# A two-layer hybrid decoder on one core: the indexer's head products as four row tiles of 32 rows, and eight transposes moved behind the first half of a weight unit

## The chip, the cores and the metric

The kernel runs on one core of a Trainium2 chip. The time is that of the device, in microseconds, from repeated executions; one further execution was profiled, and all rows below come from it. The engines of a core run side by side, each through its own queue in order, and meet at semaphores: TensorE (PE in the profile, its weight loads PEld), VectorE (DVE), ScalarE (ACT), GpSimd (POOL) and SyncE (SP), which issues nearly all DMAs.

## What is computed

The reference is a trunk of two layers on 256 tokens of width 1024, in float32. Each layer adds a block of four token mixers and then a mixture of 32 experts. The part that is edited belongs to the first mixer, sparse attention whose keys are chosen by an indexer with four heads of width 32 that share one key:

```python
iq = apply_rope(iq.reshape(B, S, IDX_HEADS, IDX_DIM), cos_i, sin_i)   # 4 heads of 32
ik = apply_rope(ik[:, :, None, :], cos_i, sin_i)[:, :, 0]             # one key of 32
...
rel = jax.nn.relu(jnp.einsum('bqhd,bsd->bqhs', iqb, ik))
score = jnp.einsum('bqh,bqhs->bqs', iwb, rel).astype(jnp.float32)
score = jnp.where(causal[None], score, -jnp.inf)
_, idx = lax.top_k(score, topk)
```

Queries come in two blocks of 128; the first sees 128 keys, the second 256. The scores only choose 64 keys for each query; the attention itself uses the other heads' queries and keys, which are rotated as well.

## The kernel before

**Weights in units.** The mixer's weights pass through a ring of nine slots of 1 MB in 36 units of two halves each. SyncE loads a unit when VectorE has emptied its slot (L1039). ScalarE writes the high part of each half into `split_hi` (`hi`, `hi_half`, L1161), VectorE the rest into `split_lo` (`lo`, `lo_half`, L1685), and TensorE forms three products for each pair of tiles (`three`, L490 to L494, called by `in_half` and `in_unit`). Four halves are split ahead; `hi_half(v)` waits until half v-4 has been used. A half of a unit such as number 6, in the layout called mixed, is 24 matmuls of 256 columns.

**Order on TensorE.** The order of all work is written out by hand, one list for each engine. After units 0 to 3 TensorE transposes the rotated indexer rows into bank 5 (L654; queries in columns 0 to 255, the key, repeated four times along the partitions, in 256 to 511). Then come units 4 and 5, and then the block that is edited (L658 to L674): eight head products (L665), a wait for the rotated rows and for the first Relu, eight transposes of the rotated attention rows `qkr` into banks 4 and 5 (L672). Units 6 and 7 follow, then the logits of the stick-breaking branch (`logits`, L587), which are products of 64 rows in two row tiles, each with a bank of its own.

**Head products.** The queries of head h lie in partitions 32h to 32h+31. The kernel before copies each head into its own block of `iqT`, a buffer [128, 4, 256] that is zero elsewhere, so that a product over all 128 rows gives that head alone. GpSimd clears `iqT` at the start of each layer (L1486, L1506, semaphore `first`), just ahead of three small loads that it issues itself (`layer_load`: normalisation gains and the spatial weights). ScalarE makes four copies of 32 partitions (L1247) and one of the key (L1248). The four products of the first query block go to bank 4, those of the second to banks 6 and 7.

**Behind the products.** ScalarE applies Relu to each block (L1253 into `zc`, L1255 into `sc`), then splits unit 7, and copies the transposed rows out (L1258, waits for `qk_T`). VectorE turns the Relu's output into scores (`index_score`, L1721) and searches the largest of them (`top_rounds`). GpSimd rotates the rows `idx` and `qkr` (L1517 to L1546).

**Elsewhere.** The same form that the change introduces, 32 rows and one bank for each of four tiles, is used at the end of each layer's experts (`scatter_expert`, L921).

Of the kernel before, what the change touches and what calls it, by code (L numbers as in the profile page):

```python
# [10 lines left out]
ACT = mybir.ActivationFunctionType  # L11
# [4 lines left out]
T = 256  # L16
DEPTH = 2
P = 128
TT = T // P
# [4 lines left out]
IH, ID = 4, 32  # L24
# [66 lines left out]
def down_name(e, l):  # L91
    return DOWNS[l][(e - 1) % RD] if e else "first"
# [5 lines left out]

PER_LAYER = dict(
    hi_done=2 * NU, lo_done=2 * NU, half_used=2 * NU, xn_act=2, tr_out=3, diag_ok=1, ir_mm=1, xT_mm=13, xT_hi=9, xT_lo=13,  # L100
    first=1, ws_T=1, ws_ready=1, block_out=22, rot_i=2, rot_a=2, idx_T=1, idx_out=1, rel_mm=2, rel_out=2,
    qk_T=1, qk_out=1, zc_mm=2, zc_out=2, zabs=4, zln=2, zarg=2, zexp=2, pT_mm=4, pT_out=4, pv_mm=4, y_out=4,
    conv_y=1, ln_var=1, ln_root=1, vn_dve=1, vn_done=1, sgu_mm=1, yb_done=1, yT_mm=3, yT_hi_out=4, yT_lo_out=4,
    la_mm=2, la_max=2, la_exp=2, gate_prod=8, gate_sum=6, mid_mm=2, wide_mm=4, x_mid=3,
# [7 lines left out]
def build(nc, x_in, positions, norm1_g, w_in, sgu_ln_g, sgu_ln_b, w_spatial, b_spatial, conv_w, w_branch,  # L112
          w_out, norm2_g, w_rg, b_rg, w_re, b_re, w_eg, w_eu, w_ed, norm_f_g, out):
    ctx = ExitStack()
    with ctx:
        def sb(name, shape, dt=F32):
            return ctx.enter_context(nc.sbuf_tensor(name, shape, dt))
# [19 lines left out]
        wide = sb("wide", [P, TT, D])  # L137
# [4 lines left out]
        br = sb("br", [P, 2, TT, 512])  # L142
# [32 lines left out]
        def att(k):  # L175
            return ring[:, (MRING * 2 + k) * HALF:(MRING * 2 + k + 1) * HALF]
        qkT_a = att(0).rearrange("p (m t) -> p m t", m=4)
        zc = att(1).rearrange("p (h s) -> p h s", h=NH)
        sc = att(2).rearrange("p (h s) -> p h s", h=NH)
# [1 line left out]
        uv = att(4).rearrange("p (t n) -> p t n", t=TT)  # L181
        vi = att(5)[:, 0:TT * 420].rearrange("p (t n) -> p t n", t=TT)

        iqT = br[:, 0, :, :].rearrange("p a n -> p (a n)").rearrange("p (h t) -> p h t", h=IH)
        qkT_c = br[:, 1, :, :].rearrange("p a n -> p (a n)").rearrange("p (m t) -> p m t", m=4)

        bdT = wide[:, 0, 0:512].rearrange("p (m t) -> p m t", m=2)
        ikT = wide[:, 0, 512:768]
        score_of = (mb[:, 0:P], mb[:, P:])
        cxT = tmpP[:, :, :].rearrange("p a n -> p (a n)").rearrange("p (m t) -> p m t", m=4)  # L190
        sig = qkr
# [23 lines left out]
        ps = ctx.enter_context(nc.psum_tensor("ps", [P, 8, 512], F32))  # L215


        def sem(name):
            return ctx.enter_context(nc.semaphore(name))
# [15 lines left out]
            sem("hi_done"), sem("lo_done"), sem("half_used"), sem("xn_act"))  # L235
        tr_out, diag_ok, ir_mm, gain_mm, gain_out = (
            sem("tr_out"), sem("diag_ok"), sem("ir_mm"), sem("gain_mm"), sem("gain_out"))
        xT_mm, xT_hi, xT_lo, first, ws_T = (
            sem("xT_mm"), sem("xT_hi"), sem("xT_lo"), sem("first"), sem("ws_T"))
        ws_ready, block_out, rot_i, rot_a, idx_T = (  # L240
            sem("ws_ready"), sem("block_out"), sem("rot_i"), sem("rot_a"), sem("idx_T"))
        idx_out, rel_mm, rel_out, qk_T, qk_out = (
            sem("idx_out"), sem("rel_mm"), sem("rel_out"), sem("qk_T"), sem("qk_out"))
# [34 lines left out]
        def layer_count(layer):  # L278

            return lambda s_, v: (s_, PER_LAYER[s_.name] * layer + v)  # L280
# [89 lines left out]
        def down_bank(e):  # L370
            return 5 * (1 - e % 2) if e >= LASTG else 5 + e % 2
# [97 lines left out]
        with nc.Block() as whole:  # L469

            @whole.tensor
            def _(pe):
# [7 lines left out]
                for l in range(DEPTH):  # L480
                    L = layer_count(l)
                    mm = nc.tensor.matmul
# [70 lines left out]
                    def in_unit(u, use, layout="natural"):  # L553
                        in_half(2 * u, use, layout)
                        in_half(2 * u + 1, use, layout)
# [93 lines left out]
                    for t in range(TT):  # L649
                        ins = mm(ps[:, 6, P * t:P * t + P], ones[:], diag[:, t, :], start=(t == 0), stop=True,  # L650
                                 skip_group_check=True)
# [5 lines left out]
                    in_unit(5, 2, "transposed")  # L657
                    pe.wait_ge(*L(idx_out, 1))  # L658
                    pe.wait_ge(*L(ws_ready, 1))
                    for t, b0 in ((0, 4), (1, 6)):  # L660
                        w = P * (t + 1)
                        for h in range(IH):
                            dst = ps[:, 4, P * h:P * h + P] if t == 0 else ps[:, 6 + h // 2,
                                                                             T * (h % 2):T * (h % 2) + T]
                            ins = mm(dst, iqT[:, h, P * t:P * t + P], ikT[:, 0:w], start=True, stop=True,  # L665
                                     skip_group_check=True)
                        ins.then_inc(rel_mm, 1)
                    pe.wait_ge(*L(rot_a, 2))
                    pe.wait_ge(*L(rel_out, 1))
                    for m in range(4):  # L670
                        for t in range(TT):
                            ins = nc.tensor.transpose(ps[:, 4 + m // 2, T * (m % 2) + P * t:T * (m % 2) + P * t + P],  # L672
                                                      qkr[:, t, P * m:P * m + P], ident[:])
                    ins.then_inc(qk_T, 1)  # L674
                    in_unit(6, 3, "mixed")
                    in_unit(7, 3, "mixed")
                    pe.wait_ge(*L(rel_out, 2))
                    emptied(2)
# [19 lines left out]
                    for g in range(NG):  # L698
                        ins = mm(ps[:, 6, P * g:P * g + P], wsT[:, g, :], vn[:, :, HD * g:HD * g + HD],
                                 start=(g == 0), stop=True, skip_group_check=True)  # L700
# [68 lines left out]
                    def last_product(k, hf, t):  # L769
                        return three(ps[:, 2 * hf + t, :], m_tile(3)(k, t), w_tile(2 * NU - 2 + k, 0, 512 * hf, 512),  # L770
                                     False, k == 1)
# [15 lines left out]
                    for k in range(2):  # L787
                        pe.wait_ge(*L(lo_done, 2 * NU - 1 + k))
                        for hf in range(2):
                            ins = last_product(k, hf, 0)  # L790
                    ins.then_inc(mid_mm, 1)
                    for k in range(2):
                        ins = last_product(k, 0, 1)
# [22 lines left out]
                       skip_group_check=True)  # L816
# [305 lines left out]
            def _(act):  # L1122
# [12 lines left out]
                for l in range(DEPTH):  # L1135
                    L = layer_count(l)
                    A = nc.scalar.activation
                    small = small_all[:, l, :]

                    def hi(u):  # L1140

                        hi_half(2 * u, l)
                        hi_half(2 * u + 1, l)
# [98 lines left out]
                    hi(5)  # L1242

                    act.wait_ge(*L(idx_T, 1))
                    act.wait_ge(*L(first, 1))
                    for h in range(IH):
                        A(iqT[ID * h:ID * h + ID, h, :], ps[ID * h:ID * h + ID, 5, 0:T], ACT.Copy)  # L1247
                    A(ikT, ps[:, 5, T:2 * T], ACT.Copy).then_inc(idx_out, 1)  # L1248
                    hi(6)
                    act.wait_ge(*L(half_used, 2 * LAST_UNIT[2] + 2))  # L1250
                    A(qkT_c[:, 0:2, :], bank(0), ACT.Copy).then_inc(block_out, 1)
                    act.wait_ge(*L(rel_mm, 1))
                    A(zc[:, 0:2, :], ps[:, 4, :], ACT.Relu).then_inc(rel_out, 1)  # L1253
                    act.wait_ge(*L(rel_mm, 2))
                    A(sc[:, :, :], ps[:, 6:8, :], ACT.Relu).then_inc(rel_out, 1)  # L1255
                    hi(7)
                    act.wait_ge(*L(qk_T, 1))
                    A(qkT_a, ps[:, 4:6, :], ACT.Copy).then_inc(qk_out, 1)  # L1258
# [2 lines left out]
                    for t in range(TT):  # L1261
                        ins = A(vc[:, t, :], ps[:, 2, BW * t:BW * t + BW], ACT.Copy, scale=ir[:, t:t + 1])
# [114 lines left out]
                    for e in range(NE):  # L1377
# [13 lines left out]
                        if e >= LASTG:  # L1391
                            ins = A(y_r[0:64, i, :], ps[0:64, down_bank(e), 0:256], ACT.Copy)
                        else:
                            for q in range(2):
                                ins = A(y_slots[g % 2][SLOTS * i:SLOTS * i + SLOTS, 256 * q:256 * q + 256],  # L1395
                                        ps[32 * q:32 * q + 32, down_bank(e), 0:256], ACT.Copy)
# [42 lines left out]
            def _(pool):  # L1439
# [22 lines left out]
                n = [2]  # L1462
# [11 lines left out]
                def layer_load(layer):  # L1474
                    for k, src in enumerate((sgu_ln_g, sgu_ln_b)):
                        pool.dma_start(lnp[:, k, :], src[layer].rearrange("(o n) -> o n", o=1)
                                       .broadcast_to([P, BW])).then_inc(layer_loaded, 16)
                    pool.dma_start(ws, w_spatial[layer].rearrange("g t s -> t g s")).then_inc(layer_loaded, 16)
# [4 lines left out]
                    pool.dma_start(wr[:, :, NG:], w_re[layer].rearrange("(c p) e -> p c e", c=C))\  # L1483
                        .then_inc(router_loaded, 16)

                nc.gpsimd.memset(iqT, 0.0).then_inc(first, 1)  # L1486
                layer_load(0)
                extra = pool.alloc_register("pool_extra_passes")
                pool.reg_mov(extra, 0)
# [4 lines left out]
                for l in range(DEPTH):  # L1494
                    L = layer_count(l)
                    if l > 0:
                        last = layer_count(l - 1)
                        pool.wait_ge(*last(down_mm, max(e for e in range(NE) if down_name(e, l - 1) == "lo0") + 1))
                        for v in range(2):
                            pool.wait_ge(*L(hi_done, v + 1))  # L1500
                            nc.gpsimd.tensor_tensor(half_view(split_lo[:, v, :], v), raw_half(v, l),
                                                    half_view(split_hi[:, v, :], v).bitcast(F32), ALU.subtract)\
                                .then_inc(lo_done, 1)
                        pool.wait_ge(x_out, l)
                        pool.wait_ge(*last(x_add, 4 * GROUPS))
                        nc.gpsimd.memset(iqT, 0.0).then_inc(first, 1)  # L1506
                        layer_load(l)

                    pool.wait_ge(*L(block_out, 1))
# [1 line left out]
                    for t in range(TT):  # L1511
                        src = vi[:, t, 256:416].rearrange("p (h s f) -> p h s f", h=H5, s=2)
                        full = vi[:, t, 256:416].rearrange("p (h f) -> p h f", h=H5)
                        a = tmpP[:, t, 0:160].rearrange("p (h f) -> p h f", h=H5)
# [19 lines left out]
                    for t in range(TT):  # L1534
                        src = uv[:, t, :].rearrange("p (h s f) -> p h s f", h=H8, s=2)
                        full = uv[:, t, :].rearrange("p (h f) -> p h f", h=H8)
                        a = tmpP[:, t, :].rearrange("p (h f) -> p h f", h=H8)
# [46 lines left out]
                    for g in range(GROUPS):  # L1584
# [3 lines left out]
                        for t in range(TT):  # L1588
                            ins = nc.gpsimd.tensor_tensor(by_slot(wpick[:, t, :]), by_slot(pick[:, t, :]),  # L1589
                                                          by_expert(wt[:, t, GE * g:GE * g + GE]), ALU.mult)  # L1590
# [632 lines left out]
```

## Time and profile before

| | us |
|---|---|
| median of three runs | 885.44 |
| lowest and highest | 884.88, 887.35 |
| span of the profiled execution, first to last instruction | 883.3 |

The profile gives no total time of its own for the profiled execution; its span lies 2.1 us under the median of the runs, which include what is around the span. The rows further down are from that execution. A line of the chain of waits says when a piece began, how long it held up the end, and what it was; a line of the timeline gives start, duration, engine, source line, operation and, in brackets, how long the engine stood idle before it and what released it. The durations in the timeline include the filling and emptying of TensorE's pipeline, so that neighbours overlap; the chain counts each moment once. Every float32 product shows as two records.

### The profile page before, as it was taken

The page shows a single profiled execution, that of the slowest core. Times are in us where ns is not written, and L with a number is a line of the kernel's source. Part 1 is how long each engine was busy: PE and PEld are TensorE (multiplying, and loading weights), DVE is VectorE, ACT ScalarE, POOL GpSimd, SP SyncE. Part 2 cuts the span into 40 slices and gives each one's busy share as a digit, 9 for nine tenths or more (in the row PEclk, how much of TensorE's full clock was granted, in tenths as well). Part 3 has the DMA queues.
Part 4 walks back from the last instruction along what each step waited for, and adds up shares of the span by engine and source line. Part 5 has one row for each costly group of instructions (what it writes and reads, how often), then busy time and mean ns, then how long its engine had stood idle before and what let it go on. Part 6 is the DMA issues. An engine that isn't in the chain of part 4 may idle for free.

```text
span 883.3 us, 20327 instructions
## 1 busy us (share of the span) xinstructions
PE 818.1 (93%) x8747; PEld 655.1 (74%) x8747; DVE 530.9 (60%) x1067; ACT 386.0 (44%) x661; POOL 119.0 (13%) x169
## 2 busy tenths in 40 slices
PE   7999999999999998876999999999999999986884
PEld 7898788888887775664589978788888876664552
DVE  5768798667545554423376788976666455544434
ACT  5646867545432222111275568674454222221113
POOL 3740101212000000000066001032200000000000
PEclk9999999999999999978999999999999999999988
DMA  9966545488979999999998464555987999999994
GB/s 303 390 227 149 187 144 189 145 366 339 385 298 419 420 418 420 420 420 421 401 368 302 150 202 134 173 173 223 402 348 273 421 420 420 418 418 420 420 420 180
DMA packets 64125, 281.47 MB, mean 319 GB/s; under 512 B 5120, under 2 KB 7248, under 8 KB 39712
## 3 DMA queue, kind: packets, MB, share of 16 engines
q1 hardware_dynamic: 62752, 278.45, 80.6%
q0 software_dynamic: 800, 1.40, 1.2%
q8 instruction: 71, 1.16, 0.5%
q10 hardware_dynamic: 480, 0.28, 0.1%
q14 instruction: 22, 0.18, 0.1%
HBM read 279.06 MB, written 1.05 MB: 317 GB/s over the span
## 4 chain that ended last, share of the span: by engine, by line
PE 69%; DMA 20%; SPq 5%; ACT 2%; DVE 2%; issue 1%; DVEq 0%; ACTq 0%
PE ps L492 14%; PE ps L494 14%; PE ps L493 14%; DMA ring<-in_w_exp_up 10%; PE ps L841 8%; DMA late<-in_w_exp_down 6%; PE ps L828 5%; PE ps L857 4%; DMA new_pair<-in_w_exp_up 3%; SPq L382 3%; PE ps L940 2%; SPq L396 2%; DMA ring<-in_w_in 2%; PE ps L604 1%; PE ps L847 1%
## 5 line engine op out<-in xcount | busy, mean ns | idle before, releaser
L1685 DVE TENSOR_TENSOR split_lo<-ring,split_hi 128x1024 fp32r<-128x1024 f32 (+1 forms) x142 | 198.0, 1432 | 36.1 <-ACT split_hi L1161 34.9
L492 PE MATMUL ps<-split_hi,hT_hi 128*128 128x512 f32 (+2 forms) x416 | 161.3, 388 | 3.0 <-DVE split_lo L1685 1.7
L1161 ACT ACTIVATE split_hi<-ring 128x1024 fp32r<-128x1024 f32 (+1 forms) x144 | 145.9, 1048 | 32.8 <-PE ps L494 29.8
L493 PE MATMUL ps<-split_lo,hT_hi 128*128 128x512 f32 (+2 forms) x416 | 157.6, 379 | 0.0
L494 PE MATMUL ps<-split_hi,hT_lo 128*128 128x512 f32 (+2 forms) x384 | 145.3, 378 | 0.0
L2105 DVE TENSOR_TENSOR wsT<-mb,ps 32x64 f32<-32x64 f32 x256 | 54.8, 214 | 142.3 <-ACT mb L1368 139.7
L1368 ACT ACTIVATE mb<-ps 128x64 f32<-128x64 f32 x64 | 14.3, 223 | 238.5 <-PE ps L841 238.5
L492 PEld LDWEIGHTS ps<-split_hi,hT_hi 128*128 128x128 f32 x416 | 78.2, 188 | 20.6 <-DVE split_lo L1685 3.8
L493 PEld LDWEIGHTS ps<-split_lo,hT_hi 128*128 128x128 f32 x416 | 78.4, 188 | 12.7
L494 PEld LDWEIGHTS ps<-split_hi,hT_lo 128*128 128x128 f32 x384 | 72.2, 188 | 13.2
L1589 POOL TENSOR_TENSOR idx<-idx,wt 128x128 f32<-128x128 f32 x32 | 12.1, 399 | 388.2 <-PE ps L863 306.3
L1395 ACT ACTIVATE first_down<-ps 32x256 f32<-32x256 f32 x112 | 41.8, 373 | 47.9 <-PE ps L857 47.2
L828 PEld LDWEIGHTS ps<-idx,wide 128*128 128x128 f32 x512 | 58.4, 192 | 5.0 <-issue 4.9
L828 PE MATMUL ps<-idx,wide 128*128 128x128 f32 x512 | 61.2, 278 | 0.0
L841 PE MATMUL ps<-ring,qkr 128*32 128x128 f32 x1536 | 49.9, 284 | 10.7 <-DMA ring<-in_w_exp_up 10.1
L841 PEld LDWEIGHTS ps<-ring,qkr 128*32 128x32 f32 x1536 | 43.5, 114 | 18.3 <-DMA ring<-in_w_exp_up 12.4
L2139 DVE COPY first_down<-ps 32x256 f32<-32x256 f32 x112 | 47.5, 424 | 14.3 <-PE ps L857 13.5
L841 PE MATMUL ps<-ring,yy 128*32 128x128 f32 x1344 | 43.6, 284 | 13.0 <-DMA ring<-in_w_exp_up 12.4
L1572 POOL TENSOR_TENSOR wide<-wide,qkr 128x1024 f32<-128x1024 f32 x10 | 33.1, 3312 | 162.6 <-DVE qkr L1861 162.6
L940 PE MATMUL ps<-first_down,wr 128*128 128x512 f32 x112 | 54.4, 618 | 0.0
L841 PEld LDWEIGHTS ps<-ring,yy 128*32 128x32 f32 x1344 | 37.7, 114 | 21.5 <-DMA ring<-in_w_exp_up 15.9
L2118 DVE TENSOR_TENSOR x<-x,ps 128x512 f32<-128x512 f32 x56 | 38.5, 688 | 15.7 <-PE ps L940 15.7
(276 smaller groups left out, 1311.8 us busy)
## 6 DMA issues: line engine op xcount, KB each, us to landing
ring<-in_w_in SPq DMA_DIRECT2D x52, 1024.0 KB, 10.4
ring<-in_w_exp_gate SPq DMA_DIRECT2D x45, 1024.0 KB, 24.0
ring<-in_w_exp_up SPq DMA_DIRECT2D x45, 1024.0 KB, 26.0
late<-in_w_exp_down SPq DMA_DIRECT2D x38, 1024.0 KB, 26.3
ring<-in_w_exp_down SPq DMA_DIRECT2D x15, 1024.0 KB, 26.6
new_pair<-in_w_exp_gate SPq DMA_DIRECT2D x10, 1024.0 KB, 18.2
new_pair<-in_w_exp_up SPq DMA_DIRECT2D x10, 1024.0 KB, 20.3
late<-in_w_exp_gate SPq DMA_DIRECT2D x9, 1024.0 KB, 24.4
```

The source lines that it names most:

```text
L492: mm(dst, st[0], mv[0], start=start, stop=False, skip_group_check=True)
L493: mm(dst, st[0], mv[1], start=False, stop=False, skip_group_check=True)
L494: return mm(dst, st[1], mv[0], start=False, stop=stop, skip_group_check=True)
L828: ins = mm(ps[:, b, P * c:P * c + P], wide[:, t, P * cc:P * cc + P], pick[:, t, :], start=(t == 0), stop=(t == TT - 1), skip_group_check=True)
L841: ins = mm(ps[32 * j:32 * j + 32, b, 0:P], hg[:, c, SLOTS * i:SLOTS * i + SLOTS], w[:, :, c, 64 * j:64 * j + 64], start=(c == 0), stop=(c ...
L940: mm(bank(banks[k]), scatT[:, t, :], y_slots[g % 2][:, 512 * hf:512 * hf + 512], start=True, stop=True).then_inc(scat_mm, 1)
L1161: A(half_view(split_hi[:, v % SPLITS, :], v), raw_half(v, l), ACT.Copy).then_inc(hi_done, 1)
L1395: ins = A(y_slots[g % 2][SLOTS * i:SLOTS * i + SLOTS, 256 * q:256 * q + 256], ps[32 * q:32 * q + 32, down_bank(e), 0:256], ACT.Copy)
L1685: V.tensor_tensor(half_view(split_lo[:, v % SPLITS, :], v), raw_half(v, l), half_view(split_hi[:, v % SPLITS, :], v).bitcast(F32), ALU.sub ...
L2105: ins = V.tensor_tensor(hid[:, par, 64 * j:64 * j + 64], silu[32 * j:32 * j + 32, par, :], ps[32 * j:32 * j + 32, b, 64:128], ALU.mult)
L2118: V.tensor_tensor(xs, xs, bank(banks[k]), ALU.add).then_inc(x_add, 1)
L2139: ins = V.tensor_copy(y_slots[g % 2][SLOTS * i:SLOTS * i + SLOTS, 256 * q:256 * q + 256], ps[32 * q:32 * q + 32, down_bank(e), 0:256])
```

## The change

The padded copy, its memset and the semaphore `first` go. Queries and key are taken out of bank 5 in one copy of 512 columns. Each head's product reads its own 32 partitions of both and writes into its own bank, 4 to 7: the first query block into columns 0 to 127, the second into 128 to 383. One semaphore step is given after all eight products instead of two; both Relus wait for it and read across the four banks. The transposes of the rotated rows now stand behind the first half of unit 6 and wait for both Relus, as they write to banks 4 and 5.

```diff
-    first=1, ws_T=1, ws_ready=1, block_out=22, rot_i=2, rot_a=2, idx_T=1, idx_out=1, rel_mm=2, rel_out=2,
+    ws_T=1, ws_ready=1, block_out=22, rot_i=2, rot_a=2, idx_T=1, idx_out=1, rel_mm=1, rel_out=2,
...
-        iqT = br[:, 0, :, :].rearrange("p a n -> p (a n)").rearrange("p (h t) -> p h t", h=IH)
+        iqT, ikT = br[:, 0, 0, 0:T], br[:, 0, 0, T:2 * T]
...
-        ikT = wide[:, 0, 512:768]
...
                     pe.wait_ge(*L(idx_out, 1))
                     pe.wait_ge(*L(ws_ready, 1))
-                    for t, b0 in ((0, 4), (1, 6)):
+                    for t in range(TT):
                         w = P * (t + 1)
                         for h in range(IH):
-                            dst = ps[:, 4, P * h:P * h + P] if t == 0 else ps[:, 6 + h // 2,
-                                                                             T * (h % 2):T * (h % 2) + T]
-                            ins = mm(dst, iqT[:, h, P * t:P * t + P], ikT[:, 0:w], start=True, stop=True,
-                                     skip_group_check=True)
-                        ins.then_inc(rel_mm, 1)
+                            rows = slice(ID * h, ID * h + ID)
+                            ins = mm(ps[:, 4 + h, P * t:P * t + w], iqT[rows, P * t:P * t + P], ikT[rows, 0:w],
+                                     start=True, stop=True, skip_group_check=True)
+                    ins.then_inc(rel_mm, 1)
+                    in_half(12, 3, "mixed")
                     pe.wait_ge(*L(rot_a, 2))
-                    pe.wait_ge(*L(rel_out, 1))
+                    pe.wait_ge(*L(rel_out, 2))
                     for m in range(4):
                         for t in range(TT):
                             ins = nc.tensor.transpose(ps[:, 4 + m // 2, T * (m % 2) + P * t:T * (m % 2) + P * t + P],
                                                       qkr[:, t, P * m:P * m + P], ident[:])
                     ins.then_inc(qk_T, 1)
-                    in_unit(6, 3, "mixed")
+                    in_half(13, 3, "mixed")
                     in_unit(7, 3, "mixed")
...
                     act.wait_ge(*L(idx_T, 1))
-                    act.wait_ge(*L(first, 1))
-                    for h in range(IH):
-                        A(iqT[ID * h:ID * h + ID, h, :], ps[ID * h:ID * h + ID, 5, 0:T], ACT.Copy)
-                    A(ikT, ps[:, 5, T:2 * T], ACT.Copy).then_inc(idx_out, 1)
+                    A(br[:, 0, 0, :], ps[:, 5, :], ACT.Copy).then_inc(idx_out, 1)
                     hi(6)
...
                     act.wait_ge(*L(rel_mm, 1))
-                    A(zc[:, 0:2, :], ps[:, 4, :], ACT.Relu).then_inc(rel_out, 1)
-                    act.wait_ge(*L(rel_mm, 2))
-                    A(sc[:, :, :], ps[:, 6:8, :], ACT.Relu).then_inc(rel_out, 1)
+                    A(zc[:, 0:2, :].rearrange("p a s -> p (a s)").rearrange("p (h s) -> p h s", h=IH),
+                      ps[:, 4:8, 0:P], ACT.Relu).then_inc(rel_out, 1)
+                    A(sc, ps[:, 4:8, P:P + T], ACT.Relu).then_inc(rel_out, 1)
                     hi(7)
...
-                nc.gpsimd.memset(iqT, 0.0).then_inc(first, 1)
                 layer_load(0)
...
-                        nc.gpsimd.memset(iqT, 0.0).then_inc(first, 1)
                         layer_load(l)
```

## Rows read from the trace of the kernel before

**Rows 1.** The page's fourth part: the chain that ended last, by engine

```profile
PE 69%; DMA 20%; SPq 5%; ACT 2%; DVE 2%; issue 1%; DVEq 0%; ACTq 0%
```

**Rows 2.** Busy time by stretch: us, busy (instructions), PEclk, DMA share, GB/s

```profile
core 0: us, PE busy (x) PEld busy (x) DVE busy (x) ACT busy (x) POOL busy (x), PEclk, DMA share, GB/s
25.00:46.00 21.00, 21.00 (x144) 19.52 (x145) 14.11 (x10) 10.47 (x15) 18.69 (x18) 1.00 1.05 389
46.00:50.00 4.00, 4.00 (x30) 3.75 (x30) 2.10 (x5) 2.30 (x4) 1.66 (x2) 1.00 1.05 387
50.00:92.00 42.00, 42.00 (x281) 37.66 (x281) 33.85 (x65) 25.01 (x30) 7.49 (x10) 1.00 0.61 167
```

**Rows 3.** The chain in time order (start, us, what): edited block, both layers

```profile
46.24 2.62 PE ps L665 x16
48.86 0.87 PE ps L672 x8
...
477.81 2.62 PE ps L665 x16
```

**Rows 4.** The same chain at the two-tile logits of the stick-breaking branch, layer 0

```profile
61.25 0.65 PE ps L587 x8
61.89 0.31 PE ps L492
62.21 0.12 PE ps L493
...
73.60 1.06 PE ps L587 x8
74.67 0.43 PE ps L492
75.10 0.24 PE ps L493
```

**Rows 5.** Timeline of TensorE (start, us, engine, line): end of layer 0's experts

```profile
437.10 1.15 PE L921 MATMUL ps<-first_down,qkr 32*128 32x256 f32 x16
438.17 1.14 PE L857 MATMUL ps<-ring,mb 128*32 128x256 f32 x16
439.25 2.01 PE L921 MATMUL ps<-first_down,qkr 32*128 32x256 f32 x32
```

**Rows 6.** The same view, ScalarE: copy of the keys, then both Relus

```profile
38.02 0.38 ACT L1248 ACTIVATE wide<-ps 128x256 f32<-128x256 f32 x1
...
47.17 0.60 ACT L1253 ACTIVATE ring<-ps 128x512 f32<-128x512 f32 x1 [0.30 <-PE ps L665]
48.90 1.02 ACT L1255 ACTIVATE ring<-ps 128x1024 f32<-128x1024 f32 x1 [1.13 <-PE ps L665]
```

**Rows 7.** The same view, VectorE and GpSimd around the edited block

```profile
39.83 4.31 DVE L1685 TENSOR_TENSOR split_lo<-ring,split_hi 128x1024 fp32r<-128x1024 f32 x2
...
61.28 0.69 DVE L1702 TENSOR_TENSOR wide<-ps,yy 128x512 f32<-128x512 f32 x1 [2.81 <-PE ps L494]
...
45.51 1.28 POOL L1546 TENSOR_TENSOR qkr<-first_down,qkr 128x512 f32<-128x512 f32 x1
```

**Rows 8.** The same view, GpSimd: start of the kernel, then of layer 1

```profile
4.35 0.94 POOL L1486 MEMSET br<- 128x1024 f32 x1
9.33 0.73 POOL L1476 DMA_DIRECT2D first_down<-in_sgu_ln_g  x1 [4.04 <-issue]
...
446.54 0.59 POOL L1476 DMA_DIRECT2D first_down<-in_sgu_ln_g  x1
```

**Rows 9.** The chain in time order, start of the kernel

```profile
3.40 14.07 DMA ring<-in_w_in
...
24.95 0.50 PE ps L492
```

**Rows 10.** Busy time by stretch, as rows 2: while GpSimd's first loads land

```profile
14.00:16.00 2.00, 2.00 (x12) 1.91 (x12) 2.00 (x5) 0.94 (x2) 0.00 (x0) 1.00 1.09 224
```

**Rows 11.** Waits of the DMA queue: us in total, times, longest us

```profile
SPq L327 <- DVE split_lo L1685: 277.9, 49, 11.6
```

More of the change, by code:

```diff
@@ L237, in build @@
             sem("tr_out"), sem("diag_ok"), sem("ir_mm"), sem("gain_mm"), sem("gain_out"))
-        xT_mm, xT_hi, xT_lo, first, ws_T = (
-            sem("xT_mm"), sem("xT_hi"), sem("xT_lo"), sem("first"), sem("ws_T"))
+        xT_mm, xT_hi, xT_lo, ws_T = (
+            sem("xT_mm"), sem("xT_hi"), sem("xT_lo"), sem("ws_T"))
         ws_ready, block_out, rot_i, rot_a, idx_T = (
```

## The prediction

> **What bounds the kernel now.** I read the page first, for who carries the span, then the busy times by stretch, then the chain of waits around the edited lines, and last the timeline of each engine there.
>
> The chain that ended last is TensorE's for 69% and a DMA's for 20% [rows 1]. In the stretch of the edit TensorE carries it alone: from 25 to 92 us it is busy in every microsecond of the three stretches [rows 2]. So time taken off TensorE's queue there is time off the path, unless the next wait takes it back. The edited work stands in the chain itself: eight head products (L665), sixteen records since each f32 product is two, for 2.62 us; directly behind them the eight transposes (L672), 0.87 us; the same in layer 1, at 477.81 [rows 3]. Nothing lies between the two pieces: the transposes' wait for the first Relu, which L1253 writes between 47.17 and 47.77 [rows 6], ended under the products. There is no stall to win in this block; what can be won is TensorE's own work.
>
> **The change part by part.**
>
> **Products, old price.** 2.62 us in each layer, all on the path [rows 3].
>
> **Products, new price.** The same 16 records, now four at a time. Two neighbours show the price. The scatter of the last experts (L921) has this very form, 32 rows and a bank for each tile: 16 records of 256 columns last 1.15 us, 32 last 2.01 [rows 5], so 16 more cost 0.86 us, four waves of 0.215. The two-tile logits (L587) show what entering and leaving costs: 8 records of 256 columns are four waves, 4 x 0.215 = 0.86 of their 1.06 us, which leaves 0.20 for entering; the first matmul behind them stands in the chain for 0.43 instead of 0.24, another 0.19 [rows 4]. The first logits are four waves of 128 columns in 0.65 us: (0.65 - 0.20)/4 = 0.11 a wave, and 0.31 - 0.12 = 0.19 behind them [rows 4]. The change has two waves of 128 and two of 256 columns: 0.20 + 2 x 0.11 + 2 x 0.215 + 0.19 = 1.04 us, say 1.05. Start to start, the scatter agrees: 438.17 - 437.10 = 1.07 for four wide waves [rows 5].
>
> What no row shows is four tiles of 32 rows with 128 columns. At worst such a wave costs as much as a wide one, 0.215, which adds 2 x 0.105 = 0.21 us in a layer; at best the 0.19 behind the block is hidden. So the block costs 0.86 to 1.26, and a layer gains 1.36 to 1.76. I take 1.57, since two-tile records of just this width ran at 0.11. Two layers: 3.14, with ends 2.7 and 3.5.
>
> The Trainium skill ("TensorE: Matmul & The Clock Gate", Measured speedup vs the span model) gives 3.07 times for four row tiles of K = 32. By that figure, an estimate from the page, the block would take 2.62/3.07 = 0.85 us and the two layers gain 3.5; it was measured at 512 columns, and no row here has that form.
>
> **The transposes behind half 12.** Eight of 0.87 us in all, as before; they only change place, so nothing is won or lost by themselves. Their waits move with them: both Relus and the rotated rows. What is queued behind that wait on TensorE is the transposes and half 13. The cover is half 12: 24 records of 0.12 [rows 4] = 2.88 us. On the clock of layer 0: the last product of unit 5 leaves the chain at 46.24 [rows 3]; the products are through at 46.24 + 0.85 = 47.1. ScalarE has finished its copy of the queries by 46.9 and is waiting; the two Relus take 0.60 and 1.02 [rows 6], so they end at about 48.8. TensorE reaches the transposes at 46.24 + 1.05 + 2.88 = 50.2. Margin 1.4 us, less some 0.3 for the queue running ahead. GpSimd's last rotated row is ready at 45.51 + 1.28 = 46.8 [rows 7], also before. Half 12 itself needs its low part from VectorE, ready at 39.83 + 4.31 = 44.1 [rows 7]. So no new stall: cost 0. Without that cover the Relus would cost 48.8 - 47.3 = 1.5 us a layer, nearly the whole gain; that is why the order of the queue matters here.
>
> **Other queues that the edit moves.** ScalarE: five copies become one; the last ended at 38.4 [rows 6], eight microseconds before the products need them, so nothing. The Relus now wait for all products, but those end (47.1) where the first four ended before (the first Relu starts at 47.17), so VectorE's scores start as now; the second Relu comes a microsecond earlier, and with it the splits queued behind it. VectorE then waits 2.81 us for unit 7 at 61.28 [rows 7]: with TensorE 1.57 us earlier and VectorE's splits 1.1 us earlier some 2.3 us of that wait stay, so VectorE is not the next bound there. ScalarE's copy of the transposed rows, with the splits of unit 8 queued behind it, comes at about 51.1 instead of 51.7.
>
> **The memset of the padded copy.** 0.94 us on GpSimd at 4.35 [rows 8], off the path. But the three small loads of the layer stand behind it on GpSimd's queue and start at 9.33 [rows 8]. Without the memset they may start up to 0.94 us earlier, into the time when the weights of unit 2 land: that DMA, 3.40 to 17.47, is in the chain, and TensorE restarts at 24.95 through it [rows 9]. These loads are costly: while they land, 224 GB/s move [rows 10] instead of 389 [rows 2]. So here the edit may lose. Bounds: 0, if the 4.04 us of idle before the first load [rows 8] end at a fixed time, and 0.94, if the loads move by the whole memset and the landing of unit 2 with them. In layer 1 the load follows the memset at once, at 446.54 [rows 8], which speaks for a shift; the unexplained 4.04 us speak against. I take 0.4. In layer 1 there is no such cost: TensorE is not waiting for a load there.
>
> **Sum.** 883.3 us of span - 3.14 + 0.4 = 880.6. Around the span lie 885.44 - 883.3 = 2.1 us, with the median of the three runs, which I leave as they are: 882.7 us. The saving is handed on: the loads of the mixer wait for VectorE's splits [rows 11], which wait for TensorE; the chain from 46 us on contains nothing that is tied to the clock.
>
> **The rivals.**
>
> **The small loads take their full price.** Start-up loses 0.94: 883.3 - 3.14 + 0.94 + 2.1 = 883.2. For it: layer 1's load right behind its memset; against: the 4.04 us of idle. The Trainium skill ("DMA: Bandwidth & Descriptors", Queues, rings and completion order) says that each DMA engine takes turns between the queues that have work, packet by packet; by that rule loads that come earlier on GpSimd's queue take their turns from unit 2, and this rival would hold. Chance 0.25.
>
> **The weight stream swallows a layer's gain.** If the experts' weights, 20% of the chain [rows 1], were already on their way at full rate when the mixer ends, a layer's 1.57 us would be lost: 884.3. Against it: those loads wait for slots which the mixer frees. Chance 0.08.
>
> **The cover fails.** If Relus that read four banks last twice as long (3.2 us instead of 1.6), both end at 50.4, and with the queue at 49.9 TensorE waits 0.5 us a layer: 883.7. Chance 0.07.
>
> **The tiles don't run side by side: slower.** If the four tiles' records followed one another, the change would not do what it says: the block would be 2.62 us and 0.39 more for entering and leaving; with 0.4 at the start, 885.44 + 0.8 + 0.4 = 886.6. If each of the 16 weight loads were exposed as well, by the 0.19 seen behind the logits, 3.0 us more a layer: 892.7. It turns slower as soon as the block costs more than 2.42 us a layer, more than twice the price above. L921 speaks against it. Chance 0.05.
>
> **How the numbers follow.** Forecast, 0.55: 882.7, with its own range 882.0 to 882.9. The bound to tell from no change is 0.3%, about what a measurement of this kernel can resolve: 2.66 us, so 882.8 on one side and 888.1 on the other. My forecast lies just inside it. Four fifths of the forecast's chance are below 882.8 (0.45), and of the first rival a tenth (0.03): faster 0.48. Slower 0.05, the last rival, rounded up. The rest, 0.47, is within. The range runs from 881.6 (the upper gain of 3.5, no loss at the start, 0.3 of scatter) to 884.4, which takes in the first three rivals and leaves out the last.
>
> **What would show it.** Right: the chain shows the products with about 0.85 us and the next matmul with 0.3; no idle time of TensorE before the transposes, which stand behind 24 records of unit 6; the second Relu ends a microsecond before them; the gap between the same matmuls of unit 4 and unit 7 is 1.57 us shorter in both layers. The start: look where GpSimd's first load begins and when the high part of half 4 does. Wrong: the eight narrow records spread over more than 0.25 us, a Relu much longer than 1.02 us, or TensorE's restart near 24.95 moved by more than 0.5 us.

## The result and the profile after

The changed kernel takes 881.27 us (median of 4 runs, 880.98 to 882.23), the kernel before 885.34 in the same measurement: ratio 0.9955, interval 0.9942 to 0.9967. So it is faster by 4.07 us (the interval is 2.9 to 5.1), where 2.7 was forecast; the time is 0.33 us below the range.

The profiled execution has a span of 880.4 us, 2.9 less than before. It was the slowest of the four: its own time is 882.23, and the spans of the others are 879.2 to 879.7. So what lies around the span is 1.7 to 1.8 us in each of the four, and not the 2.1 that the median of one set of runs and the span of another execution had given. Its chain that ended last, by engine (page, fourth part), answers to [rows 1]:

```profile
PE 71%; DMA 21%; SPq 3%; DVE 2%; ACT 2%; issue 1%; DVEq 0%; ACTq 0%
```

The bound has not changed. The busy time by stretch (columns as in [rows 2]) answers to [rows 2, 10]: TensorE still works in every microsecond of the three stretches, and while GpSimd's first loads land the rate is again low.

```profile
25.00:46.00 21.00, 21.00 (x158) 19.45 (x156) 14.44 (x11) 9.04 (x11) 18.69 (x17) 1.00 1.05 389
46.00:50.00 4.00, 4.00 (x39) 3.73 (x32) 2.64 (x6) 3.51 (x5) 0.90 (x2) 1.00 1.06 388
50.00:92.00 42.00, 42.00 (x272) 37.26 (x271) 34.67 (x70) 25.59 (x30) 7.49 (x10) 1.00 0.65 178
14.00:16.00 2.00, 2.00 (x12) 1.93 (x11) 2.00 (x5) 1.04 (x2) 0.00 (x0) 1.00 0.94 191
```

The chain in time order (start, us, what) answers to [rows 3, 9]: start, edited block of layer 0, edited block of layer 1.

```profile
3.40 13.32 DMA ring<-in_w_in
...
24.18 0.50 PE ps L491
...
45.47 0.87 PE ps L663 x16
46.34 0.32 PE ps L491
46.66 0.12 PE ps L492
...
49.40 0.87 PE ps L671 x8
...
475.35 0.87 PE ps L663 x16
476.21 0.32 PE ps L491
...
479.28 0.87 PE ps L671 x8
```

The products (now L663) take 0.87 us instead of 2.62, and the matmul behind them 0.32 instead of 0.12. The transposes (L671) take 0.87 as before, behind half 12. But the start, where the prediction expected a loss, shows a gain: unit 2's landing is at 3.40 + 13.32 = 16.72 instead of 17.47, and TensorE restarts at 24.18 instead of 24.95.

The timeline (start, us, engine, line; in brackets the idle time before and what ended it) answers to [rows 6 to 8]:

```profile
9.19 0.73 POOL L1472 DMA_DIRECT2D first_down<-in_sgu_ln_g  x1 [4.79 <-issue]
...
46.41 0.60 ACT L1249 ACTIVATE ring<-ps 128x512 f32<-128x512 f32 x1 [0.30 <-PE ps L663]
46.90 1.02 ACT L1251 ACTIVATE ring<-ps 128x1024 f32<-128x1024 f32 x1
...
50.31 1.03 ACT L1254 ACTIVATE ring<-ps 128x1024 f32<-128x1024 f32 x1 [0.50 <-PE ps L671]
...
58.94 0.69 DVE L1696 TENSOR_TENSOR wide<-ps,yy 128x512 f32<-128x512 f32 x1 [2.47 <-PE ps L493]
```

The second Relu now follows the first without a wait and ends at 47.92, 1.48 us before the transposes start. VectorE's wait for unit 7 went from 2.81 to 2.47. GpSimd's first load starts at 9.19 instead of 9.33 although 0.94 us of memset are gone: its idle time grew from 4.04 to 4.79.

Where the time went can be read from the same matmuls in both traces. In the changed kernel they start 0.76 us earlier from TensorE's restart to the first block, 2.35 behind it, 2.53 by 200 us; 2.46 ahead of the second block, 4.04 behind it, 4.11 at 680 us, where the loads of layer 1's last experts begin; and 2.87 at the end. So the two blocks give 1.59 and 1.58, another 0.16 comes at 148 to 154 us, the start 0.76, and the last stage takes 1.2 back.

### The profile page after: what moved, and what is told of

It is laid out like the page before. It is cut to its first block, busy times and chain, and to the rows that moved or that the text cites. A ratio compares the mean times of both kernels' runs of the same rounds, so it can differ in the third digit from the quotient of the medians.

```text
span 880.4 us, 20315 instructions
## 1 busy us (share of the span) xinstructions
PE 817.1 (93%) x8747; PEld 653.6 (74%) x8747; DVE 530.9 (60%) x1067; ACT 383.5 (44%) x653; POOL 117.5 (13%) x167
## 3 DMA queue, kind: packets, MB, share of 16 engines
HBM read 279.06 MB, written 1.05 MB: 318 GB/s over the span
## 4 chain that ended last, share of the span: by engine, by line
PE 71%; DMA 21%; SPq 3%; DVE 2%; ACT 2%; issue 1%; DVEq 0%; ACTq 0%
PE ps L491 15%; PE ps L493 14%; PE ps L492 14%; DMA ring<-in_w_exp_up 10%; PE ps L840 9%; DMA late<-in_w_exp_down 6%; PE ps L827 5%; PE ps L856 4%; DMA new_pair<-in_w_exp_up 3%; PE ps L939 3%; SPq L381 2%; DMA ring<-in_w_in 2%; PE ps L846 1%; PE ps L603 1%; PE ps L486 1%
```

## The experiments

The theory after the comparison: the edit is worth 3.3 us (the blocks and the 0.16), and the rest is scatter of two places that the edit doesn't touch, the landing of unit 2 and the stream of the last experts' weights. There are three rivals: the memset's removal wins the 0.76 us at the start, with the opposite sign to the prediction; the moved transposes win something by themselves; or a microsecond of TensorE in this block is worth more than one in the span.

**The memset, put back and put behind.** In the changed kernel:

```diff
+                nc.gpsimd.memset(br[:, 0, :, :], 0.0).then_inc(first, 1)
                 layer_load(0)
```

(the same for layer 1, and ScalarE waits for `first` ahead of its copy).

> The changed kernel with GpSimd's two memsets put back ahead of the layer's small loads, with ScalarE's wait for them. All else is as changed. Theory A, the memset's removal gave the 0.76 us by which TensorE restarts earlier: the restart is back near 24.95 us (unit 2 lands near 17.5), and the time is 881.3 + 0.8 = 882.1 us. Theory B, the 0.76 us is scatter between executions or comes from elsewhere in the change: the restart keeps its spread about 24.2 and the time is 881.3 us, with the ratio to the kernel before unchanged at 0.9955.

And in the kernel before (again in both layers):

```diff
-                nc.gpsimd.memset(iqT, 0.0).then_inc(first, 1)
                 layer_load(0)
+                nc.gpsimd.memset(iqT, 0.0).then_inc(first, 1)
```

> The kernel before with GpSimd's two memsets issued behind the layer's small loads instead of ahead of them. Nothing else is changed, so the head products cost 2.62 us a layer as before. Theory A: the start gains 0.76 us (restart at 24.2), time 885.3 - 0.8 = 884.5 us. Theory B: restart near 24.95 or spread about it, time 885.3 us.

With the memset kept: 881.63 us, ratio 0.9949 (0.9935 to 0.9962) to the kernel before, like the changed kernel. With the memset behind: 885.76 us, ratio 1.000 (0.9991 to 1.001). So no cost of the memset is seen, in either kernel and in either place; the times alone could hide some 0.7 us, and the traces decide. Timeline of GpSimd, memset kept:

```profile
4.35 0.94 POOL L1483 MEMSET br<- 128x1024 f32 x1
9.16 0.73 POOL L1473 DMA_DIRECT2D first_down<-in_sgu_ln_g  x1 [3.87 <-issue]
```

The same view, memset behind:

```profile
9.02 0.73 POOL L1476 DMA_DIRECT2D first_down<-in_sgu_ln_g  x1 [4.62 <-issue]
...
11.05 0.97 POOL L1487 MEMSET br<- 128x1024 f32 x1
```

The first load starts at 9.0 to 9.3 us in all four kernels, with a memset ahead of it or without. Over all traces in which the load waits for nothing, it is 9.2 to 9.5 in three with the memset ahead and 9.0 to 9.4 in six without one ahead; a shift by 0.94 is in none. The idle time ends at a nearly fixed time and swallows the memset. That is the lower of the prediction's two bounds for this step.

**The start and the last stage, in further executions of the changed kernel.** No edit.

> The changed kernel once more, to have a second execution of its start and of its last stage. Theory A: TensorE restarts at 24.2 us again, within 0.15, and the time is 881.3. Theory B: the restart lies anywhere from 24.0 to 25.0. Of the last stage: the shift against the kernel before was 4.0 us until about 860 us and 2.9 at the end of the profiled execution; if that is scatter of the experts' loads, this execution ends with another shift, between 2.5 and 4.5.

> The changed kernel a third time, on the same chip as the two below and the kernel before. The traces account for 3.3 us (1.59 a layer in the block and 0.16 behind it in layer 0); the first measurements showed 4.1 to 4.4. If the rest was scatter of the kernel before and of few runs, this comparison shows 3.3 within 0.5; if there is a gain that the trace of the block does not hold, it shows 4.1 or more again.

The first gave 881.72 us (0.9956, 0.9942 to 0.9971), the second 882.01 (0.9954, 0.9940 to 0.9969). Their traces differ by 2.55 us at the start, with nothing changed between them. The chain of the first at TensorE's restart:

```profile
23.12 0.23 PE ps L493
23.35 0.01 issue
23.36 0.50 PE ps L491
```

ScalarE's timeline there shows when it starts on unit 2:

```profile
15.91 1.06 ACT L1160 ACTIVATE split_hi<-ring 128x1024 fp32r<-128x1024 f32 x1 [1.05 <-DMA ring<-in_w_in]
```

Unit 2 landed at 15.88 us, in time: TensorE goes from one unit to the next without a wait.

The chain of the second:

```profile
3.30 15.14 DMA ring<-in_w_in
...
25.91 0.50 PE ps L491
```

And the chain of the kernel before with the memset behind has it here:

```profile
25.58 0.50 PE ps L492
```

So the restart lies anywhere from 23.4 to 25.9 us, and 24.95 and 24.18 are two draws from that; whether the memset is there makes no difference. The last stage scatters too: from the first load of layer 1's last experts to the landing of the last weights it took 188.25 us in the kernel before, 189.5, 188.2 and 189.5 in the three executions of the changed one. Both scatter more than was expected: the first of the two restarted at 23.36, below the 24.0 to 25.0 named, and its span ended 4.9 us ahead of the kernel before, beyond the 4.5. The second was to tell a gain of 3.3 from one of 4.1 or more. The medians on its chip differ by 3.4 us, but the interval, 2.7 to 5.3, holds both.

**The small loads behind unit 2.** One wait on GpSimd, in the changed kernel and in the kernel before:

```diff
+                pool.wait_ge(st_loaded[stage(2, 0)], 16)
                 layer_load(0)
```

> The changed kernel, with GpSimd waiting for the landing of unit 2 before it issues the three small loads of the first layer. If these loads take turns with the weights' stream, unit 2 then lands about 2.7 us behind unit 1, near 14.7 instead of 16.7 us, TensorE restarts near 22.2 instead of 24.2, and the time falls by 1.8 to 2.0 us to about 879.4. If unit 2's landing is late for a cause of its own, the restart stays at 24.2 and the time at 881.3. If the 4 us that GpSimd stands still before its first load follow the wait as a duration, the shift weights land near 30 us, close to where TensorE asks for them at 33, and up to 1 us is lost there.

> The kernel before, with GpSimd's three small loads of the first layer behind the landing of unit 2, as in the changed kernel with late loads, which took 880.9 us. This takes the scatter of unit 2's landing (15.9 to 18.1 us so far) out of both. If the 0.9 us that the changed kernel wins beyond its block come from the start, they are gone here: 880.9 + 3.3 = 884.2 us. If they come from behind the block, the distance stays: 880.9 + 4.3 = 885.2 us.

> The changed kernel with the small loads behind unit 2's landing, once more, now beside the changed kernel itself. If the scatter of unit 2's landing costs the changed kernel what its traces show (restart 23.4 to 24.5 us, where TensorE without a wait would be some 0.8 us earlier on the mean), this is 0.7 to 0.8 us faster than the changed kernel; if the time comes back at the loads of the experts, it is equal.

The changed kernel with late loads: 880.71 us (0.9941, 0.9928 to 0.9955) beside 881.72 for the changed kernel on the same chip, and 881.07 (0.9949, 0.9933 to 0.9965) beside 882.01. The kernel before with late loads: 884.43 (0.9988, 0.9979 to 0.9996). Timeline of GpSimd, changed kernel with late loads:

```profile
15.17 0.74 POOL L1472 DMA_DIRECT2D first_down<-in_sgu_ln_g  x1 [10.76 <-DMA ring<-in_w_in]
```

Busy time by stretch, same kernel:

```profile
12.00:26.00 14.00, 14.00 (x70) 12.93 (x71) 12.55 (x32) 13.33 (x23) 5.26 (x8) 1.00 1.04 372
```

Unit 2 now lands at 14.7 to 14.9 us, in every trace with this wait, where it landed at 15.9 to 18.4 without; and TensorE is busy through all 14 us of a stretch in which it had stood still for 1.65 in the kernel before. So it is these three loads that scatter unit 2's landing. The start keeps a smaller scatter of its own: in these four traces TensorE begins the first unit at 11.2 to 12.0 us and restarts at 23.2 to 23.9, 0.7 us apart instead of 2.55. The loads still cost their share, only of a transfer nobody waits for: unit 4 lands 4.4 us behind unit 3 in this trace, where units 2 and 3 took 2.7 each. The Trainium skill ("DMA: Bandwidth & Descriptors", Queues, rings and completion order) says that a DMA engine takes turns between the queues that have work. The trace agrees, with 4.4 us beside 2.7. The expected 1.8 us did not come: TensorE starts its first pass at 11.85 in this trace and is its own bound from there, so there is only the standing still to win, some 0.7 to 1.2 us. GpSimd's idle time of 4 us does not follow the wait: the first load starts 0.3 us behind the landing.

With unit 2's landing steady in both kernels, the edit can be weighed once more. The means are 884.42 us (11 runs) before and 881.15 (12 runs, both measurements) after: 3.27 us, beside the 3.3 that the traces show. That the two agree so closely is in part luck: the standard error is 0.36, and the two kernels ran on different chips, on which the means of the kernel before differ by up to 0.5. The times themselves scatter nearly as before: their standard deviation is 0.97 without the wait and 0.87 with it in the kernel before, 0.87 and 0.84 in the changed one. The changed kernel with late loads is the fastest version of all.

**The move alone.** The kernel before with the transposes behind half 12, products as they were:

```diff
+                    in_half(12, 3, "mixed")
                     pe.wait_ge(*L(rot_a, 2))
...
-                    in_unit(6, 3, "mixed")
+                    in_half(13, 3, "mixed")
```

> The kernel before, with nothing changed but the place of the eight transposes: behind half 12 instead of behind the products. Four times of the changed products against the kernel before show 4.1 to 4.5 us, while the block in the trace accounts for 3.2. If the move by itself wins the rest (an earlier half 12, say, that frees VectorE), this kernel takes 886.0 - 1.0 = 885.0 us. If a moved step wins nothing, as the prediction has it, it takes 886.0.

It takes 885.63 us, beside 885.62 for the kernel before (ratio 1.0009, 0.9998 to 1.002). The chain of this kernel:

```profile
45.04 2.62 PE ps L665 x16
...
50.53 0.87 PE ps L673 x8
```

The same two pieces at the same prices, 24 records apart. A moved step wins nothing here.

**The cover taken away.** The changed kernel with the transposes ahead of half 12 again, where they wait for both Relus:

```diff
                     ins.then_inc(rel_mm, 1)
-                    in_half(12, 3, "mixed")
                     pe.wait_ge(*L(rot_a, 2))
...
-                    in_half(13, 3, "mixed")
+                    in_unit(6, 3, "mixed")
```

> The changed kernel with the eight transposes back at their old place, directly behind the products and ahead of both halves of unit 6; they still wait for both Relus. If half 12 is the cover that the prediction says, TensorE now stands still for about 1.5 us a layer ahead of the transposes, and the time is 881.6 + 3.0 = 884.6 us. If the Relus need no cover, the time stays at 881.6.

It takes 887.23 us: slower than the kernel before (1.0015, 1.0004 to 1.0025), and 5.4 us slower than the changed kernel's 881.8 (median of its 15 runs). More than the 3.0 expected. This is the chain of this kernel, layer 0:

```profile
45.78 0.91 PE ps L663 x16
46.69 0.02 issue
46.72 0.03 ACT ring L1248
46.74 0.07 issue
46.81 0.02 ACTq L1158
46.83 0.38 issue
47.21 1.03 ACT ring L1250
48.24 0.14 issue
48.37 1.90 PE ps L670 x8
50.27 0.21 PE ps L491
50.49 0.21 PE ps L492
```

layer 1:

```profile
481.53 1.58 PE ps L670 x8
483.12 0.21 PE ps L491
```

and the busy time by stretch, layer 0:

```profile
46.70:48.37 1.67, 0.00 (x0) 0.03 (x1) 0.95 (x3) 1.65 (x3) 0.51 (x1) 1.00 1.05 386
48.37:50.30 1.93, 1.93 (x10) 1.93 (x11) 1.48 (x3) 1.75 (x2) 0.00 (x0) 0.52 1.04 382
50.30:53.00 2.70, 2.70 (x18) 2.70 (x18) 2.56 (x9) 1.02 (x1) 0.24 (x1) 0.71 0.54 147
53.00:60.00 7.00, 7.00 (x61) 7.00 (x60) 3.73 (x8) 2.12 (x2) 3.66 (x5) 1.00 0.58 168
```

TensorE stands still from 46.69 to 48.37, 1.68 us, close to the 1.5 of the prediction: the two Relus, one behind the other. But then the granted clock (PEclk) falls to 0.52, the lower level of 1.2 GHz: the transposes take 1.90 us instead of 0.87, and the matmuls behind them 0.21 instead of 0.12, for eight records. That is 1.68 + 1.03 + 0.7 = 3.4 us, and against the changed kernel the instructions behind fall back by 3.3 in each layer (layer 1 shows the same: 1.68 of standing still, the transposes 1.58, eleven records of 0.21). Two layers make 6.6 in this execution, where the medians differ by 5.4; its own time, 888.59, is the longest of this kernel's twelve. Whether the clock falls in every execution is not shown: one trace was taken. In none of the other twelve traces does the granted clock fall at these two places.

**The products four times over.** The loop over the eight products repeated, in the changed kernel and in the one with late loads:

```diff
+                    for _ in range(4):
-                    for t in range(TT):
+                        for t in range(TT):
```

> The changed kernel with the eight head products computed four times over. By the price of a wave (two of 0.11 and two of 0.215 us) three repeats cost 1.95 us a layer, 3.9 us in all. If TensorE's time at this place goes into the span one to one, the time is 881.6 + 3.9 = 885.5 us. If each microsecond there is worth 1.35, as 4.3 us won by a block of 3.2 would have it, it is 881.6 + 5.3 = 886.9 us.

> The changed kernel with the small loads behind unit 2's landing and the products four times over. Against the same kernel with the products once, the block is 3.9 us longer in two layers. One to one: 880.9 + 3.9 = 884.8 us. At 1.35 for each microsecond: 886.2 us.

886.10 us (1.0007, 0.9997 to 1.0017) and 885.34 (0.9994, 0.9985 to 1.0004). The chain of the first:

```profile
45.83 2.83 PE ps L664 x64
48.66 0.32 PE ps L491
```

Three more blocks take 2.83 - 0.87 = 1.96 us a layer, 0.653 each: the four waves at the prices from [rows 4, 5], 0.65. In two layers that is 3.92; at 1.35 for each microsecond it would be 5.3. With late loads the means (885.31, 881.15) differ by 4.16, without (886.14, 881.85) by 4.29, each within a standard error of 0.4 of 3.92; the medians alone, 886.10 and 885.34, lie between the two expectations. On one and the same chip, with late loads, the means (885.31, 881.38) differ by 3.93. So a microsecond of TensorE here is a microsecond of the span, and the value of 1.35 is out.

## Why the prediction was wrong

**The block: right.** 1.05 us was the price, 0.87 + 0.32 - 0.12 = 1.07 came, in both layers; entering costs 0.87 - 0.65 = 0.22 (0.20 predicted) and the matmul behind 0.20 more (0.19). The unknown, four tiles with 128 columns, was settled as taken: in the changed kernel's trace four records start nearly together, and the next four start 0.112 us behind a wave of 128 columns and 0.218 behind one of 256 (behind the very first, with the entering in it, 0.213). The figure of 3.07 times (Trainium skill, "TensorE: Matmul & The Clock Gate", Measured speedup vs the span model) is between the two that this shape gave: 2.62/1.07 = 2.4 for one block, 2.62/0.653 = 4.0 for a repeated one. In a single block of eight products the two ends are 0.42 of the 1.07 us.

**The transposes behind half 12: right, and undervalued.** No stall stands ahead of them (49.40 follows half 12's records without a gap), the margin is 1.48 us where 1.4 was worked out, the second Relu, VectorE's wait (2.47, some 2.3 predicted) and ScalarE's copy came as said. The rival of the failing cover did not come: Relus that read four banks last 0.60 and 1.02 us, as before. The price of the missing cover was taken as 1.5 us a layer; it is 1.68 of standing still and as much again through the granted clock.

**"The memset of the padded copy ... I take 0.4": this step failed.** I took a loss between two bounds. The traces show the load at 9.0 to 9.5 us with the memset ahead of it and without, so the cost is 0; the row that spoke for a shift (layer 1's load directly behind its memset, [rows 8]) had no idle time in between, and so was no neighbour of this one. The rival that gave these loads their full price fell with it: its mechanism exists, as the late loads show, but the edit does not drive it. Of the 1.43 us between 882.7 and 881.27 this term is 0.40; the block with the 0.16 behind it (3.33 instead of 3.14) is 0.19, and the other median of the kernel before (885.34 instead of 885.44) is 0.10. What remains, 0.74, belongs to no piece of the edit in the traces.

**"0.3 of scatter": this step put the time outside the range.** The lower end of 881.6 already took the start's loss as 0 and the gain as 3.5, more than the 3.3 found; the 0.3 was too small. TensorE's restart moves by 2.55 us between executions of one kernel, the last stream scatters by 1.3, and the interval of the first measurement is 1.1 us to either side of its 4.0. Over 15 runs the changed kernel's mean is 881.85, which the range takes in; so the 881.27 of the first four runs is in part luck. Over 73 runs the kernel before's mean is 885.66, so the difference is 3.8 us, with a standard error of 0.25. The traces account for 3.3, and the pair with late loads measures 3.27. I hold 3.3 for the edit's worth; that the remaining 0.5 is scatter is likely, not shown.

**The sum agreed for a wrong reason.** 880.6 us of span were predicted and 880.4 measured, but in that execution the start gained 0.76 where 0.4 were to be lost, and the last stage took back 1.2. Neither belongs to the edit. And 880.4 is the span of the slowest of the four runs.

**The other rivals.** The weight stream does not swallow the gain: the pair with late loads shows 3.27 of 3.3, with its standard error of 0.36. The tiles run side by side: 0.87 us for the block. The place of the 0.16 us at 148 to 154 us in layer 0 is the same in the traces with the new products and absent in those with the old ones; its cause was not looked into.

## What to carry to other kernels

Read a wait at the start in several executions before giving it to an edit: a landing that competes with small loads scattered here by 2.6 us, nearly what the edit is worth. A wait that puts those loads behind the landing made it steady within 0.2 us and won some 0.7 to 1.2, though the times from run to run scattered nearly as before. When a block is shortened, look what its length had covered: here the same eight products made faster, with the transposes left at their old place, where they now wait for both Relus, make the kernel slower. Before a bound is taken from the nearest row, see whether the idle time ahead of that row is the same kind.

## What was not expected

With the transposes at their old place, behind TensorE's pause of 1.68 us, the granted clock fell from 1.00 to 0.52 (a mean over the stretch; the lower level is 1.2 GHz), and it was back at 1.00 in the stretch from 53 us, after TensorE had worked without a pause since 48.37. In the changed kernel, without the pause, the same transposes ran at 1.00. And GpSimd's 4 us ahead of its first load are neither a fixed duration nor a wait for anything in the trace: they end at 9.0 to 9.5 us in every trace without the wait, whatever is ahead, and do not appear when the load is issued at 15 us. Why they end there is open.
